# A two-layer hybrid decoder trunk: the squares of each sublayer's input added up by the pool engine

### What does this kernel compute?

```python
def rms_norm(x, g):
    xf = x.astype(jnp.float32)
    y = xf * lax.rsqrt(jnp.mean(xf * xf, axis=-1, keepdims=True) + NORM_EPS)
    return (y * g.astype(jnp.float32)).astype(x.dtype)

def swiglu(x, w_gate, w_up, w_down):
    return (jax.nn.silu(x @ w_gate) * (x @ w_up)) @ w_down

for i in range(DEPTH):                  # DEPTH = 2
    y = swiglu(rms_norm(h, g[0]), ...)
    h = h + 0.5 * rms_norm(y, g[1])
    u = rms_norm(h, g[2])
    y = mixer_ab(u, ...) if i % 2 == 0 else mixer_cd(u, ...)
    h = h + rms_norm(y, g[3])
    y = swiglu(rms_norm(h, g[4]), ...)
    h = h + 0.5 * rms_norm(y, g[5])
return h[:, N_META:]
```

### What does the change do?

The adds of the squares move from VectorE's program to the pool engine's, at the head of its loop over the sublayers, with one semaphore more for the order among them. The pool engine's three memsets for mixer CD count on the semaphore that those for AB count on, and the waits for them are renumbered.

```diff
+        s_hpart = sem("h_squares_partly_added")
...
-        s_pads = sem("ab_pads_zeroed")
+        s_pads = sem("pads_zeroed")
...
-        s_cdpad = sem("cd_pads_zeroed")
...
             for k, (kind, b, _, _) in enumerate(subs):
+                for g in range(1, KD // 2):
+                    pool.wait_ge(s_hsq, KD // 2 * k + g + 1)
+                    pool.tensor_tensor(h_sq[:, 0, :, :], h_sq[:, 0, :, :], h_sq[:, g, :, :], ALU.add).then_inc(s_hpart, 1)
+                    pool.wait_ge(s_hpart, 3 * k + g)
+                pool.tensor_tensor(h_sq[:, 0, 0, :], h_sq[:, 0, 0, :], h_sq[:, 0, 1, :], ALU.add).then_inc(s_hadd, 1)
                 if kind == "ab":
...
-                    pool.memset(cq[:, :, T:TP], 0.0).then_inc(s_cdpad, 1)
+                    pool.memset(cq[:, :, T:TP], 0.0).then_inc(s_pads, 1)
                     for t in (cq, sbq):
-                        pool.memset(t[:, :, 0:N_META], 0.0).then_inc(s_cdpad, 1)
+                        pool.memset(t[:, :, 0:N_META], 0.0).then_inc(s_pads, 1)
...
                 if k == 1:
                     lo(subs[k][1] + 2)
-                for g in range(1, KD // 2):
-                    dve.wait_ge(s_hsq, KD // 2 * k + g + 1)
-                    step.done(dve.tensor_tensor(h_sq[:, 0, :, :], h_sq[:, 0, :, :], h_sq[:, g, :, :], ALU.add))
-                dve.tensor_tensor(h_sq[:, 0, 0, :], h_sq[:, 0, 0, :], h_sq[:, 0, 1, :], ALU.add).then_inc(s_hadd, 1)
...
-                    pe.wait_ge(s_cdpad, 3)
+                    pe.wait_ge(s_pads, 7)
...
-                pe.wait_ge(s_cdpad, 3)
+                pe.wait_ge(s_pads, 7)
```

### Where does the old version spend its time?

The page is one execution under the profiler, slowest core; times in us unless marked ns, Lnnn a source line. Parts: engine busy times, 40 slices in busy tenths (PEclk is TensorE's granted clock), DMA queues, the critical chain, the costliest instruction groups (busy, mean ns, idle before and its releaser), DMA issues.

```text
span 1072.6 us, 19375 instructions
## 1 busy us (share of the span) xinstructions
PE 1063.5 (99%) x8564; PEld 1035.9 (97%) x8564; DVE 719.1 (67%) x810; ACT 554.0 (52%) x655; POOL 1.7 (0%) x15
## 2 busy tenths in 40 slices
PE   9999999999999999999999999999999999999997
PEld 8999999999999999999999999999999899999986
DVE  6755654498997787665647765565488978766552
ACT  5643444377655865343545634344465776544431
POOL 0000000000000000000000000000000000000000
PEclk9999999999999999999999999999999999999999
DMA  9656555857651555655553655455643345566451
GB/s 316 201 175 202 176 163 168 168 113 211 151 150 64 155 160 161 194 169 171 178 185 124 213 180 181 163 182 175 199 148 119 119 136 179 194 191 211 153 176 39
DMA packets 173072, 180.02 MB, mean 168 GB/s; under 512 B 7508, under 2 KB 165804, under 8 KB 172988
## 3 DMA queue, kind: packets, MB, share of 16 engines
q1 hardware_dynamic: 172668, 177.66, 54.2%
q10 hardware_dynamic: 320, 1.11, 0.3%
HBM read 177.05 MB, written 1.71 MB: 167 GB/s over the span
## 4 chain that ended last, share of the span: by engine, by line
PE 94%; DVE 3%; ACT 1%; DMA 1%; issue 1%; ACTq 0%; DVEq 0%
PE ps L1916 12%; PE ps L1918 12%; PE ps L1902 12%; PE ps L1917 12%; PE ps L1907 12%; PE ps L1903 12%; PE ps L2041 5%; PE ps L2180 2%; PE ps L2024 2%; PE ps L2026 2%; PE ps L2025 2%; PE ps L2008 2%; PE ps L1975 1%; PE ps L1972 1%; PE ps L1977 1%; PE ps L2542 1%
## 5 line engine op out<-in xcount | busy, mean ns | idle before, releaser
L1239 DVE TENSOR_TENSOR w_lo<-raw,w_hi 128x2048 fp32r<-128x2048 f32 (+1 forms) x129 | 285.7, 2237 | 69.2 <-ACT w_hi L768 69.2
L768 ACT ACTIVATE w_hi<-raw 128x2048 fp32r<-128x2048 f32 (+1 forms) x129 | 240.0, 1869 | 119.2 <-PE ps L1918 114.2
L1916 PE MATMUL ps<-u,w_hi 128*128 128x272 f32 (+1 forms) x832 | 238.6, 287 | 0.0
L1918 PE MATMUL ps<-u,w_hi 128*128 128x272 f32 (+1 forms) x832 | 236.5, 284 | 0.0
L1902 PE MATMUL ps<-u,w_hi 128*128 128x272 f32 (+1 forms) x816 | 203.6, 286 | 0.3 <-DVE convw L1855 0.3
L1903 PE MATMUL ps<-u,w_hi 128*128 128x272 f32 (+1 forms) x816 | 201.9, 284 | 0.0
L1917 PE MATMUL ps<-u,w_lo 128*128 128x272 f32 (+1 forms) x656 | 187.9, 286 | 0.0
L1916 PEld LDWEIGHTS ps<-u,w_hi 128*128 128x128 f32 x832 | 156.7, 188 | 0.7 <-issue 0.4
L1918 PEld LDWEIGHTS ps<-u,w_hi 128*128 128x128 f32 x832 | 156.7, 188 | 0.0
L1902 PEld LDWEIGHTS ps<-u,w_hi 128*128 128x128 f32 x816 | 153.7, 188 | 1.2 <-issue 0.4
L1903 PEld LDWEIGHTS ps<-u,w_hi 128*128 128x128 f32 x816 | 153.6, 188 | 0.1
(11 more groups left out here) (400 smaller groups left out, 1801.1 us busy)
## 6 DMA issues: line engine op xcount, KB each, us to landing
raw<-ffn_w_up SPq DMA_DIRECT2D x33, 1024.0 KB, 5.3
raw<-ffn_w_gate SPq DMA_DIRECT2D x32, 1024.0 KB, 5.4
raw<-ffn_w_down SPq DMA_DIRECT2D x24, 896.0 KB, 4.6
raw<-ab_w_in SPq DMA_DIRECT2D x16, 1024.0 KB, 14.0
raw<-ffn_w_down SPq DMA_DIRECT2D x12, 1024.0 KB, 4.9
raw_far<-ffn_w_gate SPq DMA_DIRECT2D x11, 1024.0 KB, 5.1
raw_far<-ffn_w_up SPq DMA_DIRECT2D x11, 1024.0 KB, 5.2
raw<-cd_w_in SPq DMA_DIRECT2D x9, 1024.0 KB, 5.4
```

What stands on the lines that cost most here:

```text
L768: act.activation(w_hi[:, n % NW, 0:rows(n) * CB], raw_of(n)[:, n % NR, 0:rows(n) * CB], ACT.Copy)\
L1239: dve.tensor_tensor(dst, src, w_hi[:, n % NW, 0:rows(n) * CB].bitcast(F32), ALU.subtract)\
L1916: pe.matmul(o, wh, rhs_hi[:, kk, tok], start=first and kk == 0, stop=False)
L1918: ins = pe.matmul(o, wh, rhs_lo[:, kk, tok], start=False, stop=last and kk == rows(n) - 1)
```

### How fast was the old version?

| | |
|---|---|
| median of 3 runs | 1074.37 us (1074.33 to 1074.71) |
| profiled execution: its own time | 1074.37 us |
| span in the profile | 1072.6 us |
| PE busy | 1063.5 us (99%) |
| DVE busy | 719.1 us (67%) |
| ACT busy | 554.0 us (52%) |
| POOL busy | 1.7 us (0%), 15 instructions, all memsets |
| share of the chain that ended last | PE 94%, DVE 3%, ACT 1%, DMA 1% |
| L1356, 18 adds of 128x544 | 712 to 728 ns each |
| L1357, 6 adds of 128x272 | 441 to 443 ns each |

### Did it help?

The edit cost 1.2% of the run time.

The changed kernel takes 1087.85 us (median; 1087.51 to 1088.2), beside 1074.54 us for the kernel before in the same comparison: a ratio of 1.0123, 95% interval 1.0111 to 1.0135. It is slower by 13.3 us. The span of the profiled execution grew from 1072.6 to 1085.7 us.

What follows compares the result with a forecast made beforehand. The prediction took TensorE (99% busy) to bound the kernel. Losses of 2.8 us in the second sublayer and 5.2 us in four others sum to 8.0 us; it forecast 1081 us, a little under that, range 1073.4 to 1085.

Steps and rivals of the forecast that it cites:

- VectorE's adds are off the path but for 0.9 us in the second sublayer: Ones-matmul L1990, second sublayer: TensorE stood 0.88 us before it; about 0.9 us is all that can be won.
- the pool engine's four adds alone would be done in time in the third sublayer: Third sublayer: the chain starts near 388.35 and alone ends at 392.9, before TensorE gets there at 393.99.
- a weight subtraction would make them late: Third sublayer: if the engines exclude each other, the last add ends at 395.2 and TensorE waits 1.2 to 1.3 us.
- the sum of the losses: Second to sixth sublayers together: 8.0 us lost; about 4 with adds of 1.0 us, about 11 with 1.5 us.
- The second sublayer: Adds lose to two subtractions and end near 228.5: 3.65 us of waiting for 0.88, or 2.8 us more.
- The third to the sixth sublayer: Four sublayers, each with a TensorE wait of the third's order, 1.2 to 1.3 us: 5.2 us together.
- The first sublayer: First of the six sublayers: the forecast's sum has no term for it.
- The price of an add: Pool engine, estimated from its memsets: 1.25 us for a 128x544 add, 0.7 us for the last.
- The other side: Engines do not exclude each other, TensorE waits nowhere, 0.9 us won: 1073.5 us; with collisions too small to count, about a third.

### Why was the prediction right in its mechanism and wrong in its size?

**The main cause.** Moving the adds of the squares to the pool engine made the kernel 13.3 us slower because a pool add and VectorE's weight subtraction, both of which read two tiles of SBUF, do not run at the same time. A pool add of 128x544 takes 1.37 us alone and up to 3.47 us where it was issued behind a subtraction of 2.29 us. TensorE, which was busy 99% of the time, stands still at its matmul against ones until the sublayer's last add is done: 10.4 us in six places, where it was 0.9 us in one. Of the 13.1 us by which the span grew, 9.5 us are these waits, 2.3 us TensorE's slower clock behind the longest of them, and the rest 0.2 to 0.4 us at each of the other five. With VectorE made to wait for the pool adds from the second sublayer on, and nothing else changed, the kernel took 1076.2 us in place of 1087.9.

**What the prediction had right.** It said that VectorE's adds are off the path but for 0.9 us in the second sublayer: VectorE's busy time fell by 13.3 us, and nothing was won. It said that the pool engine's four adds alone would be done in time in the third sublayer, and that a weight subtraction would make them late if the two engines exclude each other. Both held: with VectorE made to wait they were done 0.6 us before TensorE needed them, and in the changed kernel TensorE waited 1.38 us there, beside 1.2 to 1.3 us foreseen. The order was another (the subtraction went before the third add and not before the last), but adds and subtraction follow one another in either order, and the sum is nearly the same.

The Trainium skill, page "SBUF — State Buffer", section on who interferes with whom, says that the port pair which the two engines share is an exclusive lock, held for a whole instruction by the one that issues first, and that VectorE takes it also for two SBUF inputs against a pool instruction that reads SBUF. The trace agrees on each count that it can show: the third add of the third sublayer, issued 0.05 us after the subtraction, ended 1.2 us after it; a subtraction issued into a pool add was stretched from 2.29 to 2.77 us; and a VectorE instruction with one input in PSUM ran beside a pool add without a change (0.72 us before and after).

**The step that failed: the sum of the losses. It was 8.0 us, forecast as about 7, where 13.1 us of span was lost.** It counted waiting time alone, and three terms were too small.

- The second sublayer was put at 2.8 us and lost 5.1 us. The wait itself was right (3.65 us foreseen, 3.63 us measured, 0.88 us before); that it agrees to 0.02 us is in part luck, since an add was put at 1.25 us, and one that has to wait for a subtraction ends 1.2 us after it while one alone takes 1.37 us. What follows the wait was put at nothing, without a reason: after that wait the granted clock was 0.50, that is 1.2 in place of 2.4 GHz, from 228 to 234 us, and matmuls started every 0.23 us in place of 0.13 us. That is the other 2.3 us. It belongs to the wait and not to the pool engine: a kernel with the adds on VectorE and four idle adds more in this sublayer, TensorE waiting 3.9 us, had the same clock and took 5.2 us longer than the kernel before. With the second sublayer's adds alone back on VectorE the clock stayed at 1.00 and the changed kernel took 1083.1 us (median of five runs, 1082.5 to 1092.7 us).
- The third to the sixth sublayer were put at 1.3 us each, 5.2 us, and lost 1.65, 1.64, 1.84 and 2.17 us, 7.3 us. One sublayer was worked out and taken for four: TensorE waited 1.38, 1.38, 1.59 and 2.00 us, longer in those whose chunks have 256 tokens in place of 272, since TensorE gets to the place sooner (before the change its matmul against ones stood 5.72 us behind the VectorE instruction ahead of the adds in the third sublayer, 5.50 us in the fifth and 5.16 us in the sixth). And each loss is 0.2 to 0.3 us more than the wait that the trace gives: the overlap of the matmul with the one ahead of it is lost, 0.17 us in the third, and the pair of matmuls takes 0.73 us in place of 0.62 us.
- The first sublayer was put at nothing, without a reason, and lost 0.7 us, 0.1 us of it ahead of the adds: its last add, 0.76 us alone, took 2.69 us beside a subtraction, and TensorE waited 0.35 us.

The price of an add, 1.25 us by estimate and 1.37 us by the trace, was a small part of this: four adds of a sublayer took 5.1 us where nothing ran beside them, and 4.45 us had been allowed without the gaps, but in the third sublayer, where a subtraction stood among them, they were done only 0.3 us later than foreseen.

**The other side.** That the two engines would not exclude each other (1073.5 us, a third of the chance) is refuted by the stretched instructions: a pool add of 128x544 by up to 2.1 us, the second sublayer's second subtraction by 0.5 us.

### What carries over to other kernels?

An add with two SBUF inputs that went from VectorE to the pool engine was not work in parallel here: where VectorE ran an instruction of that kind, the two took turns. An add issued behind it ended 1.2 us after it, and even alone it took 1.9 times as long as on VectorE (1.37 for 0.72 us). Look not at the free share of the engine that gets the work but at what VectorE will run in that very place, among it what the move itself lets start earlier: here the weight subtractions no longer stood behind the adds and began sooner, counted from the VectorE instruction ahead of the adds, by 0.4 us in the third sublayer and by 2.0 us in the second. And where TensorE is made to wait, read the granted clock behind the wait as well: here 3.6 us of waiting cost 2.3 us more afterwards, while waits of 1.4 to 2.0 us cost only 0.2 to 0.3 us more.

### What did the runs show of the hardware?

- A pool add of two f32 tiles takes 0.755 us for 272 columns and 1.37 us for 544, about 2.3 ns a column beside 0.14 us; VectorE's take 0.44 and 0.72 us.
- A pool add of 544 columns and VectorE's subtraction of two SBUF tiles took turns: the add that was issued 0.05 us behind the subtraction took 3.45 us, and a subtraction issued during an add took 2.77 us in place of 2.29 us. Beside a VectorE instruction with one input in PSUM (0.72 us, as before the change) the add took 1.37 to 1.38 us.
- TensorE's granted clock stayed at 1.00 after waits of 1.4 to 2.0 us and was 0.50 after waits of 3.6 and 3.9 us. It was 0.50 already in the last microsecond of the wait (first row below, TensorE idle in it, changed kernel) and was back at 1.00 from 235 us on, 5.8 us after work began at 229.2 us.

```profile
228.00:229.00 1.00, 0.00 (x0) 0.50 0.00 0
...
233.00:234.00 1.00, 1.00 (x6) 0.50 0.95 362
234.00:235.00 1.00, 1.00 (x8) 0.77 0.79 164
235.00:236.00 1.00, 1.00 (x19) 1.00 0.69 111
```
